# Layer norms by shifted running sums in a decoder kernel on one core

## The edit

The mean of the first 128 features, per token, is taken from tile 0 (one product with ones) and subtracted from every tile as it is formed. VectorE keeps running sums of the shifted tiles and of their squares while TensorE makes the residual tiles. After the last tile, four products with 32 columns of ones each put the sums of 512 tokens into a 128x128 form (tokens in four groups of 32 partitions), where mean, variance, root and reciprocal are made on 128 columns; products with a selecting constant spread them to 128x512 again. ScalarE writes the high part of x directly. The first four tiles of the next product are taken together, block by block, with a third buffer for the second chunk's weights. At a layer's start the first two projections go block by block as the x tiles come. The diff, cut to its core:

```diff
+    for j in range(ST):
+        c[32 * j, K_SEL + j * P:K_SEL + (j + 1) * P] = 1.0
...
+        def buffer(n):
+            if n in (N_XQ + 1, N_FFN + 1):
+                return 2 + n // N_FFN
+            return (n + (N_XQ < n < N_FFN + 1)) % 2
+        buffer_user = {n: max([m for m in range(n) if buffer(m) == buffer(n)], default=None) for n in range(SPLIT_CHUNKS)}
+        def w_cols(n, part, lo):
+            b = buffer(n)
+            if b < 2:
+                return w_split[b][part][:, lo:lo + P]
+            return w_lo[:, lo // S, lo % S:lo % S + P] if part else w_hi[b - 2][:, lo:lo + P]
...
+            sp.dma_start(spreads[:, :], A["consts"][:, K_SEL:]).then_inc(small_in, 16)
...
-                def norm_sums(i, z0, bank):
-                    for t in range(KT):
-                        pe.wait_ge(z_ok.sem, z_ok.at(l, z0 + t + 1))
-                        mm = pe.matmul(ps[bank][:, :], ones, zT[:, t, :], start=(t == 0), stop=(t == KT - 1))
-                        if t == 0:
-                            say_spent(mm)
-                    mm.then_inc(mean_mm.sem, 1)
-                    for t in range(KT):
-                        pe.wait_ge(sq_ok.sem, sq_ok.at(l, i * KT + t + 1))
-                        mm = pe.matmul(ps[bank + 1][:, :], ones, squares[:, t % 2, :], start=(t == 0), stop=(t == KT - 1))
-                        mm.then_inc(var_mm.sem, 1)
+                def shift(i):
+                    n = 3 * KT if i == 2 else i * KT
+                    pe.wait_ge(z_ok.sem, z_ok.at(l, n + 1))
+                    pe.matmul(ps[norm_banks(i)[2]][:, :], ones, zT[:, 0, :], start=True, stop=True).then_inc(shift_mm.sem, 1)
+                def by_tokens(bank, src, start):
+                    for j in range(ST):
+                        mm = pe.matmul(ps[bank][j * 32:(j + 1) * 32, 0:P], ones[:, 0:32], src[:, j * P:(j + 1) * P],
+                                       start=start, stop=not start)
+                        say_spent(mm)
+                    return mm
+                def spread(bank, src):
+                    for j in range(ST):
+                        mm = pe.matmul(ps[bank][:, j * P:(j + 1) * P], spreads[:, j * P:(j + 1) * P], src, start=True, stop=True)
+                    return mm
+                def norm_sums(i):
+                    b_d, b_q, _, b_mean, b_rec = norm_banks(i)
+                    n = 4 * KT if i == 2 else (i + 1) * KT
+                    pe.wait_ge(acc_d.sem, acc_d.at(l, (i + 1) * (KT - 2)))
+                    by_tokens(b_d, gates[:, 1, :], True)
+                    pe.wait_ge(acc_q.sem, acc_q.at(l, (i + 1) * (KT - 2)))
+                    by_tokens(b_q, gates[:, 0, :], True)
+                    pe.wait_ge(z_ok.sem, z_ok.at(l, n))
+                    by_tokens(b_d, zT[:, KT - 1, :], False).then_inc(dsum.sem, 1)
+                    pe.wait_ge(sq_ok.sem, sq_ok.at(l, (i + 1) * KT))
+                    by_tokens(b_q, squares[:, 1, :], False).then_inc(qsum.sem, 1)
+                    pe.wait_ge(mean_ok.sem, mean_ok.at(l, i + 1))
+                    spread(b_mean, std[:, 0:P]).then_inc(mean_bc.sem, 1)
+                    pe.wait_ge(rec_ok.sem, rec_ok.at(l, i + 1))
+                    spread(b_rec, std[:, 3 * P:4 * P]).then_inc(rec_bc.sem, 1)
+                def first_four(outs, weights, rhs, i, sig):
+                    def part(some, ks):
+                        for k in ks:
+                            pe.wait_ge(x_hi.sem, x_hi.at(l, i * KT + k + 1))
+                            for o in some:
+                                for wp in range(2):
+                                    pe.matmul(ps[outs[o]][:, :], weights(o, wp, k), rhs[0][:, k, :],
+                                              start=(k == 0 and wp == 0), stop=False)
+                            pe.wait_ge(x_lo.sem, x_lo.at(l, i * KT + k + 1))
+                            for o in some:
+                                mm = pe.matmul(ps[outs[o]][:, :], weights(o, 0, k), rhs[1][:, k, :], start=False, stop=(k == KT - 1))
+                                if k == KT - 1:
+                                    mm.then_inc(sig.sem, 1)
+                    part(range(4), range(KT // 2))
+                    part(range(2), range(KT // 2, KT))
+                    part(range(2, 4), range(KT // 2, KT))
...
+                        if t == 1:
+                            shift(i)
...
+                arrived(C_A)
+                arrived(C_G)
+                for k in range(KT):
+                    if l >= 1:
+                        pe.wait_ge(x_ok.sem, x_ok.at(l - 1, 2 * KT + k + 1))
+                    for j in range(2):
+                        mm = pe.matmul(ps[j][:, :], w(C_A + j, 0, KT, CW)[:, k, 0:P], xT[:, k, :], start=(k == 0), stop=(k == KT - 1))
+                        if k == KT - 1:
+                            mm.then_inc(proj_mm.sem, 1)
                 pe.wait_ge(par_ev.sem, par_ev.at(l, 2))
                 pe.sem_inc(rows_used, 1)
-                arrived(C_A)
-                arrived(C_G)
-                for t in range(CT):
+                for t in range(1, CT):
...
+                pe.wait_ge(f_lo.sem, f_lo.at(l, N_XQ + 2))
+                first_four((2, 3, 4, 5), lambda t, i, k: w_cols(N_XQ + t // 2, i, k * 2 * P + t % 2 * P), xq_split, 0, xq_mm)
+                xscores(0)
+                for t in range(4, KT):
+                    pe.wait_ge(xq_ev.sem, xq_ev.at(l, t - 3))
+                    split_tile(ps[2 + t % 4], N_XQ, t, xq_split, None).then_inc(xq_mm.sem, 1)
...
+                    if n == N_FFN:
+                        pe.wait_ge(f_lo.sem, f_lo.at(l, n + 2))
+                        first_four(range(4), lambda o, i, k: w_cols(N_FFN + o // 2, i, (o % 2 * KT + k) * P), x_split, 1, ffn_mm)
+                    elif n == N_FFN + 1:
+                        pass
...
-                def norm(i, bank=1):
...
+                def square(i, t):
+                    n = (3 if i == 2 else i) * KT + t + 1
+                    if t == 0:
+                        act.wait_ge(d_first.sem, d_first.at(l, i + 1))
+                    else:
+                        act.wait_ge(z_ok.sem, z_ok.at(l, n))
+                    if t >= 3:
+                        act.wait_ge(acc_q.sem, acc_q.at(l, i * (KT - 2) + t - 2))
+                    nc.scalar.activation(squares[:, t % 2, :] if t else gates[:, 0, :], zT[:, t, :], ACT.Square)\
+                        .then_inc(sq_ok.sem, 1)
+                def sqrt_table():
+                    nc.scalar.activation(std[:, S - 1:S], eps[:, 0:1], ACT.Sqrt)
+                def norm(i):
+                    square(i, KT - 1)
+                    act.wait_ge(mean_ok.sem, mean_ok.at(l, i + 1))
+                    nc.scalar.activation(std[:, P:2 * P], std[:, 0:P], ACT.Square).then_inc(msq.sem, 1)
+                    act.wait_ge(var_ok.sem, var_ok.at(l, i + 1))
+                    nc.scalar.activation(std[:, 2 * P:3 * P], std[:, 2 * P:3 * P], ACT.Sqrt, bias=eps[:, 0:1])\
                         .then_inc(std_ok.sem, 1)
                     for t in range(KT):
                         act.wait_ge(scaled.sem, scaled.at(l, i * KT + t + 1))
                         g = P_LN + 2 * i * KT + t
+                        if i < 2:
+                            nc.scalar.activation((xq_split, x_split)[i][0][:, t, :], zT[:, t, :], ACT.Identity, bias=col(g + KT),
+                                                 scale=col(g)).then_inc(x_hi.sem, 1)
                         nc.scalar.activation(xT[:, t, :], zT[:, t, :], ACT.Identity, bias=col(g + KT), scale=col(g))\
                             .then_inc(x_ok.sem, 1)
...
+                def residual_squares(i, n):
+                    high(n + 2)
+                    for t in range(3):
+                        square(i, t)
+                    high(n + 3)
+                    square(i, 3)
+                    square(i, 4)
+                    high(n + 4)
+                    square(i, 5)
+                    high(n + 5)
+                    sqrt_table()
+                    square(i, 6)
...
+                def shifted(i, t):
+                    c = ps[norm_banks(i)[2]][:, :]
+                    if t == 0:
+                        dve.wait_ge(shift_mm.sem, shift_mm.at(l, i + 1))
+                        dve.wait_ge(z_ok.sem, z_ok.at(l, (3 if i == 2 else i) * KT + 1))
+                        V.scalar_tensor_tensor(out=zT[:, 0, :], in0=c, scalar=-1.0 / P, in1=zT[:, 0, :], op0=ALU.mult, op1=ALU.add)\
+                            .then_inc(d_first.sem, 1)
+                    elif t < KT:
+                        V.scalar_tensor_tensor(out=zT[:, t, :], in0=c, scalar=-1.0 / P if i == 2 else -1.0 / (P * ALPHA),
+                                               in1=(zT if i == 2 else xT)[:, t, :], op0=ALU.mult, op1=ALU.add).then_inc(pre_ok.sem, 1)
+                def add_shifted(i, t):
+                    n = (3 if i == 2 else i) * KT + t + 1
+                    if 2 <= t:
+                        q = i * (KT - 2) + t - 1
```

(282 more changed lines are left out.)

85 lines of the change are left out of this document (43 added, 42 removed).

## The program it belongs to

```python
def layer_norm(x, g, b):
    xf = x.astype(jnp.float32)
    mu = jnp.mean(xf, axis=-1, keepdims=True)
    var = jnp.mean(jnp.square(xf - mu), axis=-1, keepdims=True)
    y = (xf - mu) * lax.rsqrt(var + LN_EPS)
    return (y * g.astype(jnp.float32) + b.astype(jnp.float32)).astype(x.dtype)
...
    for l in range(DEPTH):
        y = hybrid_mixer(x, cos, sin, mix_w_in[l], mix_b_in[l], mla_q_norm[l], mla_w_uq[l],
                         mla_kv_norm[l], mla_w_ukv[l], conv_dw_w[l], conv_dw_b[l],
                         conv_norm_g[l], conv_norm_b[l], mix_w_o[l])
        x = layer_norm(ALPHA * x + y, ln1_g[l], ln1_b[l])
        y = memory_cross_attention(x, mem, xa_w_q[l], xa_w_kv[l], xa_w_o[l])
        x = layer_norm(ALPHA * x + y, ln2_g[l], ln2_b[l])
        y = swiglu_ffn(x, ffn_w_in[l], ffn_w_down[l])
        x = layer_norm(ALPHA * x + y, ln3_g[l], ln3_b[l])
```

## Baseline

| what | value |
|---|---|
| median of three runs | 2942.95 us |
| the profiled execution's own time; its span | 2946.23 us; 2944.4 us |
| TensorE busy; VectorE; ScalarE | 2661.2 us (90%); 1197.9 us (41%); 697.3 us (24%) |
| first norm of layer 0: last residual product ends; next product starts | 352.17; 376.34 us |
| second norm of layer 0: last residual product ends | 510.23 us |
| third norm of layer 0: last product ends; last x tile done; layer 1's product starts | 897.60; 924.34; 925.68 us |
| third norm of layer 1: last product ends; last x tile done; load of the context lands | 1785.12; 1811.85; 1824.24 us |

### One profiled run, no edit

One profiled execution on the slowest core, in us unless ns is written; L12 is line 12 of the kernel. 1 busy time (PEld: TensorE's weight loads), 2 busy tenths in 40 slices (PEclk: granted clock), 3 DMA queues, 4 the chain that ended last, 5 costly groups with the idle time before them and its releaser, 6 DMA issues.

```text
span 2944.4 us, 32956 instructions
## 1 busy us (share of the span) xinstructions
PE 2661.2 (90%) x14262; PEld 1697.4 (58%) x14262; DVE 1197.9 (41%) x1821; ACT 697.3 (24%) x1112; POOL 152.7 (5%) x102
## 2 busy tenths in 40 slices
PE   6999989899998999989899996899688787999997
PEld 3445666688884445666588883464578633443432
DVE  3963343533333963244533332245554513122112
ACT  1252231322212152231322223213312203100101
POOL 0000000000000000000000000520223201000000
PEclk8999999999999999999999998899899898999999
DMA  3234211223322234212233323002000115999997
GB/s 139 82 115 143 74 61 52 62 83 112 95 79 89 79 118 143 72 58 58 57 87 107 100 79 123 29 29 72 16 3 2 73 71 191 421 421 421 421 421 308
DMA packets 243222, 380.26 MB, mean 129 GB/s; under 512 B 21737, under 2 KB 182790, under 8 KB 218374
## 3 DMA queue, kind: packets, MB, share of 16 engines
q1 hardware_dynamic: 243078, 378.15, 35.8%
HBM read 376.02 MB, written 2.10 MB: 128 GB/s over the span
## 4 chain that ended last, share of the span: by engine, by line
PE 81%; DVE 8%; DMA 6%; ACT 4%; issue 1%; SPq 0%; ACTq 0%; DVEq 0%; PEldq 0%
PE banks L906 33%; PE banks L882 11%; PE banks L1577 8%; PE banks L1222 8%; PE banks L1347 4%; DMA arena<-in_w_up 2%; DMA arena<-in_w_gate 2%; PE banks L892 1%; PE banks L1148 1%; PE banks L898 1%; PE banks L1523 1%; DMA ring<-in_w_gate 1%; PE banks L1124 1%; DVE arena L2551 1%; PE banks L1047 1%
## 5 line engine op out<-in xcount | busy, mean ns | idle before, releaser
L1796 ACT ACTIVATE w_hi<-ring 128x2048 fp32r<-128x2048 f32 (+1 forms) x100 | 174.7, 1747 | 538.1 <-PE banks L906 538.1
L906 PE MATMUL banks<-ffn_x_hi,w_hi 128*128 128x512 f32 x704 | 276.7, 393 | 18.5 <-DVE ffn_x_lo L2254 18.5
L2240 DVE TENSOR_TENSOR w_lo<-ring,w_hi 128x2048 fp32r<-128x2048 f32 (+1 forms) x100 | 207.8, 2078 | 199.3 <-ACT w_hi L1796 199.0
L906 PE MATMUL banks<-ffn_x_lo,w_hi 128*128 128x512 f32 x704 | 274.9, 390 | 0.0
L906 PE MATMUL banks<-ffn_x_hi,w_lo 128*128 128x512 f32 x704 | 274.9, 390 | 0.0
L882 PE MATMUL banks<-xT,ring 128*128 128x512 f32 x384 | 170.9, 607 | 5.5 <-DMA ring<-in_mix_w_in 4.9
L2289 DVE SCALAR_TENSOR_TENSOR arena<-arena,taps 128x512 f32<-128x512 f32 x240 | 166.1, 746 | 2.5
L906 PEld LDWEIGHTS banks<-ffn_x_hi,w_hi 128*128 128x128 f32 x704 | 132.7, 188 | 52.8 <-issue 17.9
L1222 PE MATMUL banks<-zT,ring 128*128 128x512 f32 x320 | 145.0, 611 | 7.7 <-issue 6.9
L2471 DVE TENSOR_TENSOR squares<-gates,banks 128x512 f32<-128x512 f32 x44 | 30.2, 687 | 297.9 <-PE banks L906 297.9
L906 PEld LDWEIGHTS banks<-ffn_x_hi,w_lo 128*128 128x128 f32 x704 | 132.7, 188 | 27.8
(11 more groups left out here) (398 smaller groups left out, 4244.8 us busy)
## 6 DMA issues: line engine op xcount, KB each, us to landing
ring<-in_ffn_w_in SPq DMA_DIRECT2D x88, 512.0 KB, 5.1
ring<-in_w_down SPq DMA_DIRECT2D x30, 1024.0 KB, 23.3
arena<-in_w_gate SPq DMA_DIRECT2D x29, 1024.0 KB, 23.3
arena<-in_w_up SPq DMA_DIRECT2D x29, 1024.0 KB, 22.5
ring<-in_w_gate SPq DMA_DIRECT2D x26, 1024.0 KB, 22.2
ring<-in_w_up SPq DMA_DIRECT2D x26, 1024.0 KB, 23.0
arena<-in_w_down SPq DMA_DIRECT2D x26, 1024.0 KB, 25.1
ring<-in_w_mod SPq DMA_DIRECT2D x24, 1024.0 KB, 7.3
```

Of the source, the lines that this page charges most:

```text
L906: mm = pe.matmul(bank[:, :], weights(wp, k), rhs(rp, k), start=(k == 0 and wp == rp), stop=(k == n - 1 and wp == 1))
L1796: nc.scalar.activation(w_split[n % 2][0][:, 0:m], raw[n % 2][:, 0:m], ACT.Copy).then_inc(f_hi.sem, 1)
L2240: V.tensor_tensor(lo[:, 0:m], raw[n % 2][:, 0:m], hi[:, 0:m].bitcast(F32), ALU.subtract).then_inc(f_lo.sem, 1)
```

## Expected

At each norm nothing overlaps: TensorE has ended its last residual tile and waits for the normed x. Savings of 64, 12 to 13 and 8 us, about 85 less 1, were to give 2856 us (2838 to 2876 in 8 of 10 cases).

## On the chip

The kernel now needs 3.2% less time.

After the change the kernel takes 2849.68 us (median of four executions, 2844.51 to 2852.50) against 2943.98 us, a ratio of 0.9679 with a 95% interval of 0.9661 to 0.9698: 94.3 us less. The profiled spans are 2846.6 and 2944.4 us, so this pair of executions lies 97.8 us apart, 3.5 us more than the medians.

| stretch | before, us | after, us | saved |
|---|---|---|---|
| layer 0, start of first residual to start of second | 158.28 | 138.73 | 19.55 |
| layer 0, start of second residual to the last product | 430.94 | 414.64 | 16.30 |
| last product of layer 0 to the end of layer 1's first projections | 99.19 | 87.79 | 11.40 |
| layer 1, start of first residual to start of second | 158.24 | 141.24 | 17.00 |
| layer 1, start of second residual to the last product | 430.94 | 412.31 | 18.63 |

A forecast was written before the change was run, and what follows sets the result against it.

The forecast's parts named there:

- A norm loses 28 us, and 12 of them stay: Each of four norms before a split product loses 28 us of TensorE's time; 12 stay, so 16 are saved, four times 64.
- The low clock at the next product's start: After the idle time of a norm, TensorE's low clock costs about 2 us in the next product.
- The product that takes the first tile's mean for the shift: The extra product for the shift costs 0.9 us in each of the four norms.
- Four tiles together keep TensorE fed: After a norm, four tiles give TensorE 2.7 us of work per x block, which VectorE makes in some 1.9 us.
- At the layers' boundary the load of the gate projection's weights ends the wait: Between layers, these weights land about 15 us after the last product and end the wait; 12 to 13 us saved.
- The last norm saves 8 us: In the last norm the eight x tiles still follow each other; 8 us saved, and later stages move up by them.
- The way to the other side: VectorE's 4.7 us per residual tile doesn't fit under 5.45 us with handoffs, holding 32 tiles 3 us each: 2955 us; slower 0.02.
- The sum: All savings over the kernel: about 85 us, less 1 us for the added constant, with 2856 us predicted.
- the added constant: A constant added by the change, put at a cost of 1 us against the summed savings.

## Looking back

### Why the prediction was right, and where its terms missed

The forecast was 2856 us (2838 to 2876) and faster; measured were 2849.68 us. The main cause of the measured 94 us is that most of a layer norm left the path between one product and the next. In the first norm of layer 0 the gap between the last residual product and the next product was 24.17 us without the change and is 7.46 us with it. Three runs give parts of the change their prices, each with one part undone: with the same squares and additions done after the last tile instead of between the tiles the kernel took 2891.10 us (41.4 more); with the next product made tile by tile instead of four tiles together it took 2873.20 us (23.5 more); with the statistics on 512 columns and no spreading it took 2871.29 us (21.6 more). The parts lean on one another, and an undone part also leaves TensorE at its lower clock for longer, so these prices needn't add up to the gain; but each is a sizeable part of it. That ScalarE writes the high part of x, and that a layer's first two projections take the x tiles as they come, was not undone in a run of its own.

Point by point:

- **A norm loses 28 us, and 12 of them stay.** The loss was read rightly: three tiles of the next product, 16.3 us of work at 0.227 us a product, were done 44.6 us after the last residual product (352.17 to 396.81). What stays was sized at 9 us up to the next product and measured 7.46: the one narrow sum that still follows the last tile took 0.43 us, not 1, handoffs and small steps 0.3, not 1, and variance and root were done while TensorE spread the mean. The low clock at the next product's start was put at 2 us; in the first norm twelve products took 4.39 us where 2.72 would do at 0.227 us each, so 1.7 us, and in the other three the same difference was 2.1, 2.7 and 0.3. The product that takes the first tile's mean for the shift was put at 0.9 us, and the residual stretch grew from 43.79 to 44.69 us. Four norms saved 19.55, 16.30, 17.00 and 18.63 us, together 71.5 where 64 was forecast.
- **Four tiles together keep TensorE fed.** Right: after a norm VectorE has one tile of x ready (one block of the next product's input) every 1.8 us, against 2.7 us of products for it, and after the first block the four tiles ran through without a wait. It is a needed part of the change: with the tiles one after another, TensorE follows VectorE's blocks through the first tile.
- **At the layers' boundary the load of the gate projection's weights ends the wait.** Right in kind, since these weights landed at 878.84 us and the product started at 878.93; 11.4 us were saved where 12 to 13 were forecast. The landing was put at about 15 us after the last product, and it was 17.2 us in the trace before (914.79 after 897.60) and 17.1 in the one after. The step was incomplete, too, as it named these weights alone. With them issued ahead of the layer's parameter rows the wait was still 17.7 us, now ended by the rows, which share the queue. Both loads stand behind the norm.
- **The last norm saves 8 us.** Too small: 12.2 us were saved. The x tiles were done 15.26 us after the last product instead of 26.73: the chain ahead of them was shorter than forecast, as above, and a tile came every 1.2 us. The load of the context that follows was 0.75 us shorter besides (7.31 for 8.06 us), which has nothing to do with the norm.
- **The way to the other side,** that VectorE's added work would hold up the residual tiles, didn't come: the residual stretch grew by 0.9 us, which is the shift's product itself (two entries, 0.86 us), and VectorE stood idle for 1.34 us before the last tile. The 4.7 us of work a tile that were held against it have a low part of the weights in every tile, and only four of the eight tiles get one.
- **The sum.** Its terms, 64, 12 to 13 and 8, less 1 us for the added constant, are some 84 us and give 2859 us from 2942.95, not the 2856 that was forecast; no term stands for these 3 us, and they brought the forecast nearer to the result by chance. Nothing of the 1 us for the constant can be seen: the first residual begins at 308.38 us before and 308.37 after.

So the mechanism and the sign held. The terms that missed were the four norms (64 for 71.5) and the last norm (8 for 12.2), both because the short chain that stays was taken for longer than it is, and the landing of the weights at the layers' boundary, taken for earlier than it is.

### What to carry to other kernels

When a reduction stands between two products, ask of each of its steps whether it needs the last tile: here all but one square, one addition and a short sum did not. With those squares and additions put back behind the last tile the kernel was 41.4 us slower, in the first norm 6.7 us for the work itself and 3.6 us for the sums and spreadings behind it, which then found TensorE at half clock. Once that chain is short, the next product must be fed at the pace at which its input now comes, so take as many output tiles together as make one input block last longer than the next one takes to come. Small tiles of statistics pay in every step, in the sums, in the elementwise steps and in the reciprocal (0.87 for 3.35 us). The two products that spread them again take 1.10 and 1.17 us, nearly all that the short reciprocal saves, but the first of them hides variance and root; on the full width the next product started 3.6 us later (11.04 for 7.46).

### What the runs showed of the hardware that was not expected

The clock that TensorE had at the start of the product after a norm differed from norm to norm in one and the same run. These are the first 5 us of it in the four norms of the changed kernel that a split product follows. A line has the stretch and its length, busy time and entries of five engines, and then, third from the end, the granted clock as a share of 2.4 GHz; the last window begins 1.6 us ahead of the product:

```profile
360.50:365.50 5.00, 4.98 (x16) 4.07 (x17) 5.00 (x10) 4.66 (x7) 0.00 (x0) 0.70 0.00 2
499.50:504.50 5.00, 4.97 (x14) 4.00 (x15) 5.00 (x10) 4.65 (x7) 0.00 (x0) 0.60 0.01 3
1200.60:1205.60 5.00, 5.00 (x12) 3.94 (x13) 5.00 (x10) 4.66 (x7) 0.00 (x0) 0.50 0.00 0
1340.00:1345.00 5.00, 3.44 (x15) 2.87 (x16) 5.00 (x9) 4.33 (x6) 0.00 (x0) 1.00 0.00 0
```

The gap ahead was alike in all four, 7.5 to 8.0 us with small products in it, and the first eight products took 3.46, 3.75, 3.75 and 2.10 us. That is part of why four equal norms saved between 16.3 and 19.6 us: between the two that the feed-forward follows (the second and the fourth, 16.30 and 18.63) the clock accounts for the whole difference, 1.8 us in the first twenty products and 0.5 in the spreading ahead of them. The Trainium skill, TensorE: Matmul & The Clock Gate, Part 1, states that the number of slow products at a kernel's start differs from run to run of the same kernel; this trace shows the like at four starts behind a gap, within one run.

Before the change ScalarE's load of the table for the root stood in the chain with 1.28 us, between the last square and the root (at 367.02 us in the first norm); the change calls a root on one column ahead of the last tile, and the load left the chain (it now stands at 346.46 us, during the residual). The Trainium skill, ScalarE: Activation LUTs, section What ACT_TABLE_LOAD costs, gives 1283 ns for the load, and this trace agrees.
